# Prompt attention: the tiles with 128 and 256 keys of a pair of heads as one unit of the pipeline

**Profiler page.** How to read it: one execution, slowest core, us unless ns; L and a number is a source line. 1 busy time by engine, 2 the same in 40 slices (tenths; PEclk the granted TensorE clock), 3 DMA queues, 4 the chain that set the end, 5 groups by cost and what they waited for, 6 DMA issues and landing times. The chain is left out here.

```text
span 2276.7 us, 40502 instructions
## 1 busy us (share of the span) xinstructions
PE 2006.9 (88%) x15288; PEld 1641.5 (72%) x15288; DVE 1228.2 (54%) x2551; ACT 896.6 (39%) x1520; POOL 152.7 (7%) x445
## 2 busy tenths in 40 slices
PE   7996787759879999999798599799997799999997
PEld 5994465535569999876597455567775599999675
DVE  4224598877565555534622378544444745564445
ACT  2210454437424454433211277444443235443431
POOL 3001100100001111000000000001000011111000
PEclk9997799879999999999798599899998899999998
DMA  6357798532326656522245271233321266564421
GB/s 168 126 186 231 208 385 310 227 122 67 118 72 220 209 194 212 173 79 85 74 115 150 73 229 34 50 153 117 140 94 63 77 203 203 194 216 161 139 79 70
DMA packets 170269, 342.80 MB, mean 151 GB/s; under 512 B 38494, under 2 KB 107150, under 8 KB 166138
## 3 DMA queue, kind: packets, MB, share of 16 engines
q1 hardware_dynamic: 153054, 200.79, 27.9%
q10 hardware_dynamic: 13116, 85.19, 11.1%
q0 software_dynamic: 3968, 55.06, 6.2%
HBM read 313.44 MB, written 98.40 MB: 181 GB/s over the span
## 5 line engine op out<-in xcount | busy, mean ns | idle before, releaser
L235 PE MATMUL ffn_acc<-x_h,ffn_wh 128*128 128x288 f32 x1408 | 303.5, 297 | 12.3 <-DVE ffn_wl L227 12.3
L235 PE MATMUL ffn_acc<-x_l,ffn_wh 128*128 128x288 f32 x1408 | 302.8, 297 | 0.0
L235 PE MATMUL ffn_acc<-x_h,ffn_wl 128*128 128x288 f32 x1408 | 302.5, 297 | 0.0
L235 PEld LDWEIGHTS ffn_acc<-x_h,ffn_wh 128*128 128x128 f32 x1408 | 228.2, 190 | 13.2 <-DVE ffn_wl L227 13.1
L235 PEld LDWEIGHTS ffn_acc<-x_l,ffn_wh 128*128 128x128 f32 x1408 | 228.1, 190 | 0.0
L235 PEld LDWEIGHTS ffn_acc<-x_h,ffn_wl 128*128 128x128 f32 x1408 | 228.1, 190 | 0.0
L227 DVE TENSOR_TENSOR ffn_wl<-ring,ffn_wh 128x2048 fp32r<-128x2048 f32 (+1 forms) x88 | 154.3, 1756 | 74.4 <-ACT ffn_wh L2151 74.4
L2097 PE MATMUL ffn_acc<-ffn_wh,x_h 128*128 128x512 f32 x352 | 143.7, 408 | 7.8 <-DVE ffn_wl L227 7.8
L2168 ACT COPY ffn_ext<-ffn_acc 128x288 f32<-128x288 f32 x88 | 35.4, 402 | 272.2 <-PE ffn_acc L235 267.7
L2099 PE MATMUL ffn_acc<-ffn_wh,x_l 128*128 128x512 f32 x352 | 139.8, 397 | 0.0
L2098 PE MATMUL ffn_acc<-ffn_wl,x_h 128*128 128x512 f32 x352 | 139.2, 395 | 0.0
(11 more groups left out here) (452 smaller groups left out, 4141.9 us busy)
## 6 DMA issues: line engine op xcount, KB each, us to landing
out_s_b_kv<-state_b_kv ACTq DMA_DIRECT2D x80, 768.0 KB, 7.8
ring<-ffn_up SPq DMA_DIRECT2D x44, 1024.0 KB, 5.4
ring<-ffn_down SPq DMA_DIRECT2D x44, 512.0 KB, 3.4
sb_k<-state_b_kv SPq DMA_DIRECT2D x8, 2048.0 KB, 11.0
sb_v<-state_b_kv SPq DMA_DIRECT2D x8, 2048.0 KB
proj_ab_w<-w_in_ab SPq DMA_DIRECT2D x11, 1024.0 KB, 5.4
ring<-w_in_c SPq DMA_DIRECT2D x7, 1024.0 KB, 5.4
hT_ab<-proj_ab_stage ACTq DMA_DIRECT2D x22, 288.0 KB, 2.1
```

The lines of the kernel that those rows point to most:

```text
L235: done = pe.matmul(o, weights, x, start=start, stop=stop)
```

**Timings so far.**

| | before |
|---|---|
| median of 3 executions, us (lowest to highest) | 2283.09 (2282.4 to 2285.43) |
| profiled execution, us | 2278.52 |
| its span, us | 2276.7 |
| TensorE matmul busy, us (share) | 2006.9 (88%) |
| VectorE busy, us (share) | 1228.2 (54%) |
| ScalarE busy, us (share) | 896.6 (39%) |
| first call (`pab`), scores to last copy of output, us from the start | 501.8 to 584 |
| second call (`pc`), the same | 1303.7 to 1453.5 |

**Task.**

```python
def window_attend(q, q_pos, k, v, k_pos, tab):
    ...
    dist = q_pos[:, None] - k_pos[None, :]
    mask = (dist >= 0) & (dist < C_WIN) & (k_pos[None, :] >= 0)
    logits = jnp.einsum('bqgjd,bkgd->bqgjk', qg, k) * SCALE
    bias = tab[t5_bucket(dist)].reshape(n, nk, KV_C, G_C).transpose(0, 2, 3, 1)
    p, _ = masked_softmax(logits + bias[None], mask[None, :, None, None, :])
    o = jnp.einsum('bqgjk,bkgd->bqgjd', p.astype(v.dtype), v)
```

**Change tried.** The first two query tiles of a pair and branch (128 and 256 keys) become one unit; the tiles of 384 and 512 keys stay units of their own. In the merged unit the scores of tile 0 lie in columns 0 to 127 and those of tile 1 in columns 128 to 383 of the same PSUM bank, and likewise in the buffers of shifted scores, probabilities and transposed probabilities. Shift, exponential and scaling are still one instruction for each tile and head. There is one reciprocal, one copy of the transposed block (2 x 384 columns) and one round of signals for a unit. The values' matmuls set their start flag only in the first tile of the pair.

```diff
+    TILES_OF = ((0, 1), (2,), (3,))
+    AT = (0, P, 0, 0)
...
-        per_pair = NQ * parts
+        per_pair = len(TILES_OF) * parts
...
-        units = [(m, i, part) for m in range(len(pairs)) for i in range(NQ) for part in range(parts)]
+        units = [(m, tiles, part) for m in range(len(pairs)) for tiles in TILES_OF for part in range(parts)]
...
+        def blocks(u):
+            return sum(i + 1 for i in units[u][1])
...
             def scores(u):
...
+                for i in tiles:
+                    L = (i + 1) * P
+                    sel = branches[br]["sel"] and i > 0
                     for hd in range(2):
+                        r = slice(hd * HD, (hd + 1) * HD)
+                        mm = pe.matmul(logit[u % 2][hd][:, AT[i]:AT[i] + L], q[r, m % 3, i * P:(i + 1) * P], kT[r, br, key_group(br, h), 0:L],
+                                       start=True, stop=not sel)
+                        if not sel and i == tiles[-1]:
+                            mm.then_inc(logit_ready, 1)
+                    if sel:
+                        for hd in range(2):
+                            mm = pe.matmul(logit[u % 2][hd][:, AT[i]:AT[i] + L], keep.ident_bf[:, :], sel_bias[:, i - 1, 0:L],
+                                           start=False, stop=True)
+                            if i == tiles[-1]:
+                                mm.then_inc(logit_ready, 1)
...
             def turn(u):
...
-                    for kt in range(i + 1):
+                    for kt in range(blocks(u)):
...
             def values(u):
...
+                for i in tiles:
+                    for kt in range(i + 1):
+                        for hd in range(2):
...
+                            at = AT[i] + kt * P
+                            last = pe.matmul(out[m % 2][hd * HD:(hd + 1) * HD, i * P:(i + 1) * P], v, pT[:, u % 2, hd, at:at + P],
+                                             start=(part == 0 and i == 0), stop=(part == parts - 1 and kt == NQ - 1))
...
             def copy_turned(u):
-                L = (units[u][1] + 1) * P
+                L = blocks(u) * P
...
-                        act.activation(probs[:, u % 3, hd, 0:L], shifted[:, u % 2, hd, 0:L], ACT.Exp, bias=nmax[:, u % 2, hd:hd + 1],
-                                       scale=-1.0, accum_out=total[:, u % 3, hd:hd + 1]).then_inc(probs_ready, 1)
+                        for n, i in enumerate(units[u][1]):
+                            c = slice(AT[i], AT[i] + (i + 1) * P)
+                            last = act.activation(probs[:, u % 3, hd, c], shifted[:, u % 2, hd, c], ACT.Exp, bias=nmax[:, u % 2, n, hd:hd + 1],
+                                                  scale=-1.0, accum_out=total[:, u % 3, n, hd:hd + 1])
+                        last.then_inc(probs_ready, 1)
...
             def shift(u):
...
+                    for n, i in enumerate(tiles):
...
+                        last = dve.tensor_tensor_reduce(out=shifted[:, u % 2, hd, c], in0=logit[u % 2][hd][:, c], in1=bias, scale=-1.0, scalar=FLOOR,
+                                                        op0=ALU.add, op1=ALU.min, accum_out=nmax[:, u % 2, n, hd:hd + 1])
+                    last.then_inc(shifted_ready, 1)
...
             def weigh(u):
...
-                dve.reciprocal(weight[:, u % 3, :], total[:, u % 3, :]).then_inc(weighed, 1)
+                dve.reciprocal(weight[:, u % 3, 0:N, :], total[:, u % 3, 0:N, :]).then_inc(weighed, 1)
...
+                    for n, i in enumerate(tiles):
+                        w, e = weight[:, u % 3, n, hd:hd + 1], probs[:, u % 3, hd, AT[i]:AT[i] + (i + 1) * P]
...
+                    last.then_inc(scaled, 1)
```

More of the change, by code:

```diff
@@ L565, in prompt_attention_phase @@
         pT = p.sb("pT", [P, 2, 2, SEQ])
-        nmax = p.sb("nmax", [P, 2, 2])
-        total = p.sb("total", [P, 3, 2])
-        weight = p.sb("weight", [P, 3, 2])
+        nmax = p.sb("nmax", [P, 2, 2, 2])
+        total = p.sb("total", [P, 3, 2, 2])
+        weight = p.sb("weight", [P, 3, 2, 2])
         logit = [[p.ps(f"logit{i}_{hd}", [P, SEQ]) for hd in range(2)] for i in range(2)]
@@ L623, in scores @@
             def scores(u):
-                m, i, part = units[u]
+                m, tiles, part = units[u]
                 br, h = pairs[m][2][part]
-                L = (i + 1) * P
-                sel = branches[br]["sel"] and i > 0
                 if u == 0:
                     pe.wait_ge(k_scaled, len(branches))
-                if i == 0 and part == 0:
+                if tiles[0] == 0 and part == 0:
                     pe.wait_ge(q_in[m % 3], 16 * (m // 3 + 1))
@@ L633, in scores @@
                     pe.wait_ge(shifted_ready, 2 * (u - 1))
[L634 to L640, removed]
-                    for hd in range(2):
-                        pe.matmul(logit[u % 2][hd][:, 0:L], keep.ident_bf[:, :], sel_bias[:, i - 1, 0:L],
-                                  start=False, stop=True).then_inc(logit_ready, 1)
+                for i in tiles:
+                    L = (i + 1) * P
+                    sel = branches[br]["sel"] and i > 0
+                    for hd in range(2):
+                        r = slice(hd * HD, (hd + 1) * HD)
[9 more added lines that the diff above has]
+                                mm.then_inc(logit_ready, 1)
             def turn(u):
-                i = units[u][1]
                 pe.wait_ge(scaled, 2 * (u + 1))
@@ L662, in values @@
                 pe.wait_ge(copied, u + 1)
-                if m >= 2 and i == 0 and part == 0:
+                if m >= 2 and tiles[0] == 0 and part == 0:
                     pe.wait_ge(mixed, m - 1)
[L665 to L670, removed]
+                for i in tiles:
+                    for kt in range(i + 1):
+                        for hd in range(2):
+                            g = (h + hd) // (b["heads"] // b["kv"])
+                            v = tok[:, kt, b["v"] + g * HD:b["v"] + (g + 1) * HD]
+                            at = AT[i] + kt * P
+                            last = pe.matmul(out[m % 2][hd * HD:(hd + 1) * HD, i * P:(i + 1) * P], v, pT[:, u % 2, hd, at:at + P],
+                                             start=(part == 0 and i == 0), stop=(part == parts - 1 and kt == NQ - 1))
                 last.then_inc(out_ready, 1)
@@ L716, in shift @@
                         dve.wait_ge(probs_ready, 2 * (u - 2) + hd + 1)
[L718 to L721, removed]
+                    for n, i in enumerate(tiles):
+                        L = (i + 1) * P
+                        c = slice(AT[i], AT[i] + L)
+                        row = table[:, m % 3, hd, 0:L]
+                        bias = bass.AP(tensor=row.tensor, offset=row.offset + L - 1, ap=[list(row.ap[0]), [-1, L]])
+                        last = dve.tensor_tensor_reduce(out=shifted[:, u % 2, hd, c], in0=logit[u % 2][hd][:, c], in1=bias, scale=-1.0, scalar=FLOOR,
+                                                        op0=ALU.add, op1=ALU.min, accum_out=nmax[:, u % 2, n, hd:hd + 1])
+                    last.then_inc(shifted_ready, 1)
             def weigh(u):
-                m, i, part = units[u]
-                L = (i + 1) * P
+                m, tiles, part = units[u]
+                N = len(tiles)
                 br, h = pairs[m][2][part]
@@ L731, in weigh @@
                     dve.wait_ge(scaled, 2 * (u - 2))
-                dve.reciprocal(weight[:, u % 3, :], total[:, u % 3, :]).then_inc(weighed, 1)
+                dve.reciprocal(weight[:, u % 3, 0:N, :], total[:, u % 3, 0:N, :]).then_inc(weighed, 1)
                 dve.wait_ge(weighed, u + 1)
                 for hd in range(2):
[L735 to L740, removed]
+                    for n, i in enumerate(tiles):
+                        w, e = weight[:, u % 3, n, hd:hd + 1], probs[:, u % 3, hd, AT[i]:AT[i] + (i + 1) * P]
+                        if gate is None:
+                            last = dve.tensor_scalar(e, e, w, None, ALU.mult)
+                        else:
+                            c = gate + h + hd
+                            last = dve.tensor_scalar(e, e, w, keep.gate_tok[:, i, c:c + 1], ALU.mult, ALU.mult)
+                    last.then_inc(scaled, 1)
             def mix_in(m):
```

**Outcome.** New time over old: 0.9894, so faster.

| | before | after |
|---|---|---|
| median of 4 executions, us (lowest to highest) | 2282.74 (2275.99 to 2285.43) | 2258.23 (2252.89 to 2261.26) |
| ratio to before (95% interval) | 1 | 0.9894 (0.9866 to 0.9923) |
| profiled execution, its span, us | 2278.52, 2276.7 | 2257.28, 2255.4 |
| first call, first score load to the start of the last copy of the output, us | 82.2 | 72.2 |
| second call, the same, us | 149.8 | 135.9 |

In the profiled executions the two calls together are 10.0 + 13.9 = 23.9 us shorter, while the spans differ by 21.3 us: no part of that gain lies outside the calls. The period of a pair is the distance between successive copies of the output on VectorE; it repeats within 0.02 us from pair to pair in the second call and in the pairs with selection.

What follows compares the result with a forecast made beforehand. TensorE was taken to bound the kernel (busy 136.7 of 144 us in the second call). 24 merges at 0.54 us save 13 us, waits give back 1 us: 2271 us predicted, range 2265 to 2278.

Steps and rivals of the forecast that it cites:

- What bounds the phase: Second call: TensorE bounds it, busy 136.7 of 144 us, against VectorE 114.3 and ScalarE 111.5.
- The gap's size: TensorE's group openings: a merge removes gaps of 0.17 + 0.17 + about 0.2, 0.54 us; 24 merges give 13 us.
- scores still draining: Gap before transposes, 0.33 us: about 0.2 goes with a merge; in a short unit part is scores still draining.
- The waits: Transposes' weight load waiting for VectorE's scaled probabilities: a few tenths of a wait at merged units, 1 us given back in all.
- Its ceiling on the old loss in the second call: Second call before: matmuls hide all but a part of 30.6 us of waiting; TensorE idles 7 us at most.
- The way to the other side: Each of 24 merged units stalls TensorE 0.8 us more: 19 us come back, 2289 us; slower given 0.03.

**Why the prediction was wrong.**

The main cause, in numbers: the change took 24.5 us off 2282.7 (ratio 0.9894), about half from TensorE's own order (its sequence of groups when nothing waits) and half from waits. Taken from the steady period, the time from one pair of heads to the next, 24 merges of two tiles into one unit save about 0.51 us each in TensorE's order, 12 us. The transposes' waits for VectorE's scaled probabilities fell from 0.95 to 0 us a pair in the first call's pairs without selection, from 0.88 to 0 in those with selection and from 1.06 to 0.25 in the second call: 14 us. Of these 26 us about 2 don't show in the calls' lengths, which also contain filling and draining the pipeline.

- **What bounds the phase: right, but for the waits.** The prediction held that TensorE, running scores, transposes and values of three units in turn, sets the period. Its own order is 17.10 of the 18.16 us of a pair in the second call before, the rest is waits. With the reciprocals and copies split again into as many as before the change, a pair took the same 16.30 and 8.03 us, so VectorE's and ScalarE's saved instructions lay beside the path.
- **The gap's size: right.** TensorE's groups each open with a small gap, and a merge removes one set of them. Put at 0.54 us a merge, the saving measured 8.53 - 8.03 = 0.50 us in the first call and (17.10 - 16.06) / 2 = 0.52 in the second, each a period less its waits.
- **What the gap is:** the prediction counted it and gave no cause, but for scores still draining. I first took it for the price of a wait, which the runs refuted. Three extra fulfilled waits in each merged unit cost nothing (16.30 and 8.03 us again). Alternating transposes and values twice more for each merge, with no unit more, put 0.17 us before each added group and 0.30 us on the period. The rows give the loaded weights a shape, 64\*128 for scores, 128\*128 for transposes, 128\*64 for values, and each of these changes is a change of shape. The Trainium skill, in "TensorEngine Tiling (Array Packing)", section "Key Properties", says that changing the tiling mode, not just the tile, drains TensorE. The trace agrees, if these shapes are such modes: the weight load was idle for 0.33 us from 256-key scores to the selection's bias product (64\*128 to 128\*128), and for 0.01 to 0.13 us from that bias product to the transposes (128\*128 both), whose loads started with bias matmuls still running.
- **The waits: here the prediction failed.** Of the transposes' wait for VectorE's scaled probabilities it expected "a few tenths of a wait there, about what the uneven order loses now, and give back 1 us in all", since the merged unit has four shifts and four scalings on VectorE. It weighed the merged unit's load, and didn't ask which units stand side by side. In the old order of the first call the 512-key scores shared an iteration with the small units' transposes and values, so TensorE passed through it in 2.01 us, while VectorE had two 512-key shifts and two 384-key scalings to do; then came the 128-key scores, 0.43 us, and TensorE stood for 0.95 us, once a pair. With units of 384, 384 and 512 keys the same iteration takes 2.89 us, and VectorE is done 0.41 us before the transposes start. The term stood as 1 us of loss and measured about 14 us of gain in the steady pairs. Its ceiling on the old loss in the second call, 7 us from the idle time of TensorE's matmuls, was too low as well: from starts it is about 8 x 1.06 = 8.5 us.
- **That the waits go by the sizes that meet and not by the count of units** is shown twice. With the 128- and 384-key tiles merged instead, so the units are 512, 256 and 512 keys but just as few, a pair of the second call took 17.03 us instead of 16.30 and the kernel 2267.4 us, 0.9953 (0.9928 to 0.9978) of before: the waits were back at 1.00 us (0.25 with the even merge), TensorE's own order was 16.03 (16.06). And in the kernel before, taking the four tiles in the order 384, 128, 512, 256 made a pair 19.40 us instead of 18.16, with waits of 2.31 us and the same order of 17.09, and the kernel 0.3% slower (1.0031, 1.0003 to 1.0060), with no instruction added. No run changed VectorE's own order, in which a unit's shifts stand ahead of the scalings of the unit before it; whether that alone would have removed the waits stays open.
- **How the rows misled.** The profile's waits view, which adds up an engine's idle time, gave 30.6 us of idle weight load for the second call's transposes before the change and gives 29.8 after, though the true loss fell from about 8 x 1.06 to 8 x 0.25 us. Most of that idle time stands behind scores still streaming (0.76 us behind 512 keys) and costs nothing. The loss could have been had from the starts in the timeline before: scores to transposes, less the shortest such distance seen for scores of the same size.
- **The way to the other side**, which the prediction gave as its strongest rival, was a stall of 0.8 us more for each merged unit. The most that was seen behind a merged unit of 384 keys is 1.10 - 0.85 = 0.25 us, at one of two in a pair.

**What to carry to other kernels.**

In a pipeline where engines work on units of different age, compare the engines iteration by iteration with the sizes that actually meet there; a light iteration of one engine beside a heavy one of another was a wait here although the sums over a pair left room, and units of more even size removed most of it. Size a wait from the starts of groups against the shortest distance that the same shapes show, not from the idle time that the waits view adds up. A fulfilled semaphore wait between matmuls of one shape was free here (16.30 and 8.03 us a pair with and without), a change of the weights' shape was not (0.30 us for two): batch products of one shape, and don't alternate.

**What the runs showed of the hardware.**

In the two calls TensorE's weight loads paused 0.17 us before scores (64\*128) and before values (128\*64), and at least 0.13 us before transposes (128\*128) behind scores. With two more such changes for each merge a plain pair took 0.30 us longer, so about 0.15 us of each reached the period. Extra waits that were already fulfilled left the periods at 16.30 and 8.03 us. From a bf16 product to an f32 one of the same shape, 128\*128, loads went on with the matmuls ahead still running (idle for 0.01 to 0.13 us).

At the start of the second call, after TensorE had stood for about 11 us until the keys were scaled, its granted clock over the first 12 us was 0.50, its lower level (1.2 GHz) throughout, in the run with reciprocal and copy split; the averages over both levels were 0.84 after and 0.65 before. At the lower level the step from the first transposes to the next scores took 1.48 us, against 0.80 in the kernel after, where the clock was at the upper level (1.00) by then. The call with the split was 2.1 us longer than after while its steady pairs were equal.
